# Two elementwise products of a chunked recurrence moved from GpSimd to VectorE

**Trace summary.** How to read it: one execution, slowest core, us unless ns; L and a number is a source line. 1 busy time by engine, 2 the same in 40 slices (tenths; PEclk the granted TensorE clock), 3 DMA queues, 4 the chain that set the end, 5 groups by cost and what they waited for, 6 DMA issues and landing times. The chain is left out here.

```text
span 2839.5 us, 48429 instructions
## 1 busy us (share of the span) xinstructions
PE 2726.6 (96%) x20434; PEld 2226.6 (78%) x20434; DVE 1513.2 (53%) x2273; ACT 1199.3 (42%) x1941; POOL 850.1 (30%) x476
## 2 busy tenths in 40 slices
PE   8989988999999999899989999999999999999999
PEld 6777877888888877778778888888787778888887
DVE  7565577357526475655863565364886543521120
ACT  5564665233212245645742332222545543442331
POOL 2343020024444423520200344443002224344433
PEclk9989999999999999899999999999999999999999
DMA  5102103333323331021033333232522223333322
GB/s 177 58 4 88 60 3 98 100 115 96 104 82 104 89 98 53 4 89 60 3 113 96 111 97 110 83 108 71 123 76 75 65 65 98 97 97 97 97 82 82
DMA packets 414585, 236.30 MB, mean 83 GB/s; under 512 B 24244, under 2 KB 404770, under 8 KB 413730
## 3 DMA queue, kind: packets, MB, share of 16 engines
q1 hardware_dynamic: 413490, 233.18, 28.2%
q10 hardware_dynamic: 880, 0.02, 0.0%
HBM read 226.88 MB, written 6.29 MB: 82 GB/s over the span
## 5 line engine op out<-in xcount | busy, mean ns | idle before, releaser
L2425 POOL TENSOR_TENSOR WLO<-RAW,WHI 128x1024 fp32r<-128x1024 f32 (+1 forms) x199 | 522.1, 2629 | 964.5 <-ACT WHI L2261 964.5
L146 PE MATMUL PS<-HHI,WHI 128*128 128x512 f32 x2016 | 795.8, 395 | 5.4 <-DVE WLO L3157 2.2
L147 PE MATMUL PS<-HLO,WHI 128*128 128x512 f32 x2016 | 787.2, 390 | 0.0
L148 PE MATMUL PS<-HHI,WLO 128*128 128x512 f32 x2016 | 786.7, 390 | 0.0
L146 PEld LDWEIGHTS PS<-HHI,WHI 128*128 128x128 f32 x2016 | 379.9, 188 | 98.1 <-issue 7.4
L147 PEld LDWEIGHTS PS<-HLO,WHI 128*128 128x128 f32 x2016 | 380.2, 189 | 80.3 <-issue 2.6
L148 PEld LDWEIGHTS PS<-HHI,WLO 128*128 128x128 f32 x2016 | 380.1, 189 | 79.8
L2261 ACT CAST WHI<-RAW 128x1024 fp32r<-128x1024 f32 (+1 forms) x202 | 221.7, 1102 | 508.4 <-PE PS L148 492.8
L2414 DVE TENSOR_TENSOR X<-X,PS 128x512 f32<-128x512 f32 x48 | 33.0, 688 | 334.1 <-PE PS L148 334.1
L3219 POOL TENSOR_TENSOR WLO<-RAW,WHI 128x1280 fp32r<-128x1280 f32 x31 | 91.3, 2947 | 317.7 <-ACT WHI L3102 317.7
L2397 DVE SCALAR_TENSOR_TENSOR ACC<-GP,PARS,ACC 128x512 f32<-128x512 f32 x88 | 163.0, 1853 | 3.1
(11 more groups left out here) (502 smaller groups left out, 4757.2 us busy)
## 6 DMA issues: line engine op xcount, KB each, us to landing
RAW<-in_w_up SPq DMA_DIRECT2D x88, 512.0 KB, 3.7
RAW<-in_w_mlp SPq DMA_DIRECT2D x64, 512.0 KB, 4.0
RAW<-in_w_in SPq DMA_DIRECT2D x46, 512.0 KB, 3.8
RAW<-in_w_down SPq DMA_DIRECT2D x32, 704.0 KB, 4.4
RAW<-in_w_in SPq DMA_DIRECT2D x20, 1024.0 KB, 5.0
RAW<-in_w_gate SPq DMA_DIRECT2D x32, 512.0 KB, 4.0
RAWQ<-in_w_in SPq DMA_DIRECT2D x24, 512.0 KB, 3.7
RAW<-in_w_out SPq DMA_DIRECT2D x24, 512.0 KB, 5.2
```

Of the source, the lines that this page charges most:

```text
L146: e.matmul(out, wh, xh, start=first and n == 0, stop=False)
L147: e.matmul(out, wh, xl, start=False, stop=False)
L148: last = e.matmul(out, wl, xh, start=False, stop=final and n == len(quads) - 1)
L2425: pool.tensor_tensor(slot(WLO, u), source(u), slot(WHI, u), ALU.subtract).then_inc(lo_s, 1)
```

**Starting point.**

- median of three runs: 2848.97 us (2845.37 to 2849.48)
- the profiled execution's own time: 2841.33 us
- its span in the trace: 2839.5 us
- TensorE matmul busy: 2726.6 us, 96%
- VectorE busy: 1513.2 us, 53%
- ScalarE busy: 1199.3 us, 42%
- GpSimd busy: 850.1 us, 30%

**Task.**

```python
def step(state, inp):
    q_n, k_n, i_n, b_n = inp
    dec = jnp.exp(jnp.where(incl, b_n[:, :, :, None, :] - b_n[:, :, None, :, :], -jnp.inf))
    att = jnp.einsum('bhtd,bhsd,bhtsd->bhts', q_n, k_n, dec)
    o = (jnp.einsum('bhtd,bhdv->bhtv', q_n * jnp.exp(b_n), state)
         + jnp.einsum('bhts,bhsv->bhtv', att, i_n))
    last = b_n[:, :, -1:, :]
    state = (state * jnp.exp(last[:, :, 0, :])[..., None]
             + jnp.einsum('bhsd,bhsv->bhdv', k_n * jnp.exp(last - b_n), i_n))
    return state, o
```

**Change tried.** The two functions leave GpSimd's list and join VectorE's. There the queries of chunk m (m of 1 to 3) are made for both lanes at level turn n = 1, after the gather of level 1; the keys of chunk m (m of 0 to 2) at n = 3 for lane 0 and at n = 4 for lane 1, each after the gather of that level. The wait of the keys for the scaling of the chunk before (`S["x"]`) is dropped, and one wait of the queries on `kd` is added.

```diff
             @block.gpsimd
             def _(pool):
-                def keys_decayed(m, d):
-                    pool.wait_ge(S["es"][d], m + 1)
-                    if m:
-                        pool.wait_ge(S["x"][1], 2 * m * LEVELS)
-                    if m == 2:
-                        pool.wait_ge(S["st"][d], 1)
-                    pool.tensor_tensor(kd_of(m, d), keys(m, d).rearrange("p (h n) -> p h n", h=4), B[d]["ES"][:, :, :], ALU.mult).then_inc(S["kd"][d], 1)
-
-                def queries_decayed(m, d):
-                    pool.wait_ge(S["e"][d], 8 * m + 4)
-                    if m == 3:
-                        pool.wait_ge(S["o"][d], 2)
-                    pool.tensor_tensor(qe_of(m, d), q_of(m, d), B[d]["E"][:, :, 0, :], ALU.mult).then_inc(S["qe"][d], 1)
-
                 for d in lanes:
                     pool.wait_ge(S["fh"][d], 1)
                     pool.tensor_tensor(B[d]["FL"][:, :], LF[:, row(0, d), :], B[d]["FH"][:, :], ALU.subtract).then_inc(S["fl"][d], 1)
-                for d in lanes:
-                    keys_decayed(0, d)
-                for m in range(1, CH):
-                    if m + 1 < CH:
-                        for d in lanes:
-                            keys_decayed(m, d)
-                    for d in lanes:
-                        queries_decayed(m, d)
...
+                def keys_decayed(m, d):
+                    dve.wait_ge(S["es"][d], m + 1)
+                    if m == 2:
+                        dve.wait_ge(S["st"][d], 1)
+                    dve.tensor_tensor(kd_of(m, d), keys(m, d).rearrange("p (h n) -> p h n", h=4), B[d]["ES"][:, :, :], ALU.mult).then_inc(S["kd"][d], 1)
+
+                def queries_decayed(m, d):
+                    dve.wait_ge(S["e"][d], 8 * m + 4)
+                    if m == 2:
+                        dve.wait_ge(S["kd"][d], 2)
+                    if m == 3:
+                        dve.wait_ge(S["o"][d], 2)
+                    dve.tensor_tensor(qe_of(m, d), q_of(m, d), B[d]["E"][:, :, 0, :], ALU.mult).then_inc(S["qe"][d], 1)
...
                         if n == 2 and m + 1 < CH:
                             for d in lanes:
                                 low(m + 1, d)
+                        if n == 1 and m:
+                            for d in lanes:
+                                queries_decayed(m, d)
+                        if n in (3, 4) and m + 1 < CH:
+                            keys_decayed(m, n - 3)
```

**Predicted.** TensorE was taken to bound the chunks' turns and VectorE the inside of the levels. Returned VectorE time counted 0 and late fourth heads 5.44 + 8.17 = 13.6 us, giving 2862.6 us from the median 2848.97, range 2852 to 2870.

**Outcome.** The kernel needs nearly the same time, 0.46% more.

The changed kernel takes 2860.81 us, median of 8 runs (2854.71 to 2867.14), against 2848.56 us for the kernel before on the same chip (8 runs, 2845.37 to 2850.4). The ratio is 1.0046 with an interval of 1.0033 to 1.0058: slower by 9.4 to 16.5 us. The profiled execution took 2864.29 us, with a span of 2862.5 us.

What follows compares the result with a forecast made beforehand.

Steps and rivals of the forecast that it cites:

- The bound: TensorE runs without a pause at the chunks' turns, VectorE sets the pace inside the levels, where added time is paid.
- What is removed: 24 products leave GpSimd; 19.5 us of VectorE's time come back, all at the turns, taken at 0.
- The hold-up: VectorE's copies at the turns, slowed beside GpSimd's products: 18.5 us lost, its removal worth 0, at most some 0.5.
- The first rival: At the turns, the hold-up of VectorE is on the path: faster by 5.1 us, or 9.9 with waits; chance 0.08.
- The wait on `kd`: ScalarE's lane 1 exponential into `ES` waits for VectorE's keys, delaying TensorE's fourth head in chunks 0 to 2: 13.6 us.
- What would show it: Signs: copies 1.85 us per chunk, products 0.69, fourth-head waits 1 to 2 in chunks 0 to 2, VectorE idle after copies.
- The queries: Two queries behind the gather of level 1 put 1.2 us ahead of level 3 in chunks 1 to 3, hidden in 3.
- the second rival: The late exponential is covered and only the queries count: +3.6 us, 2852.6, no change that can be told; chance 0.14.
- the late exponential: ScalarE's exponential into `ES` of lane 1 for the next chunk, waiting for lane 1's keys behind the gather of level 4.
- The clock rival: New pauses lower TensorE's granted clock in the four chunks that pause twice: 4 to 7 us more, 2867 to 2870; chance 0.12.
- The rule against the change: Skill rule to relieve a saturated VectorE, read as all 24 products landing on the path: 24 x 0.60 = 14.4 us.
- The base: 13.6 us added to the profiled 2841.33 gives 2854.9; to the runs' median 2848.97 it gives 2862.6.

Runs made afterwards that it cites:

- e_turns: The change with keys and queries of chunks 1, 2 at the turns, chunk 0's keys ahead of the first scaling: 2847.12 us, ratio 0.9996 to the kernel before.
- e_es2q: The change with a second place for `ES` and the queries of chunks 1 and 2 at the turns: 2847.67 us, ratio 1.0004 to the kernel before.
- e_lock: The kernel before with GpSimd's keys of chunks 1, 2 and all queries cut to 2 of 128 columns per head: 2846.0 us, ratio 0.9988.
- c_after3: The changed kernel, unaltered, traced again: 2861.33 us in the traced execution.
- c_after2: The changed kernel, unaltered, traced again: 2863.31 us in the traced execution.
- e_queries: The kernel before with the queries alone moved to VectorE, keys left on GpSimd: 2851.81 us, ratio 1.0023 to the kernel before.
- e_es2: The change with a second place for `ES` of chunks 1 and 3, VectorE's list untouched: 2851.56 us, ratio 1.0025 to the kernel before.
- c_after: The changed kernel again, unaltered, as a control: 2861.45 us against 2847.96, ratio 1.0046.
- c_before: The kernel before, unaltered, traced again: 2840.37 us in the traced execution.

**Why the prediction was right, by its steps.**

**The bound.** Right for the turns: e_turns put 16 products there at no cost that can be measured. Too wide for the levels: "time put on it inside the levels is paid" holds for the queries, ahead of level 3, but not as such. In e_es2q twelve keys stand inside the levels and are not paid; in the change they are, for the wait that hangs on them.

**What is removed.** The 1.85 us for eight copies stands in every chunk, and the turns kept their length (77.2 us for 77.4). The hold-up was taken at 0, at most 0.5 us; e_lock gave 0.9 to 6.0, not all of it surely the copies', and e_turns, which is rid of the hold-up too, gained nothing that can be told. The first rival (faster) needed more than 13.6 us of gain there. By the Trainium skill, page "SBUF — State Buffer", section "Who interferes with whom", GpSimd and VectorE lock each other out of their shared port pair; the copies agree (520 ns in the mean with GpSimd's products beside most of them, 218 without). That the lock was nearly all off the path here, e_lock shows.

**The wait on `kd`.** Right in mechanism, and in size but for the first pass's chunk 0. From the gather of level 1 to the fourth head the second pass took 7.66, 6.79 and 6.80 us in chunks 0 to 2 and now takes 8.94, 10.14 and 10.15: longer by 1.28, 3.35 and 3.35 where 1.34, 3.42 and 3.41 were expected. The first pass gives 1.55, 0.65 and 3.30 by the same reading, where 1.10, 0.98 and 3.36 were. The sum is 13.48 us for 13.6. The whole chunks are longer by 13.25 in this pair of traces. The 1.55 us of the first pass's chunk 0 are another thing: there TensorE did not wait for ScalarE at all, it came late behind a stretch at a granted clock of 0.50. In c_after3, which has 1.00 there, it waits 0.98 us and is 0.98 later than before. That the sum fits to 0.1 us is therefore in part luck. What repeats is the start in chunks 1 and 2: 10.14 to 10.18 us after the gather in both passes of all four traces of the change.

**What would show it.** The wait ahead of the fourth head was to be 1 to 2 us in each chunk; the first pass has 0, 1.60 and 0.76, the second 0.40, 0.68 and 1.60. The start was right, the wait was not, because TensorE often comes to this point late already: from level 3, and with a lower clock. In c_after2 and c_after3, which keep the full clock ahead of it in chunks 1 and 2, all eight waits there are 1.60 to 1.61 us. The products take 0.68 to 0.69 us. VectorE has its new idle time after the copies, but not for the decays of the next chunk: the 1.68 us ended with TensorE's level 6, the 1.85 and 1.99 with the states.

**The queries.** Taken at 1.2 us per chunk. Alone (e_queries) they cost 3.9 us in chunk 2 over both passes, 2.0 in each, and 6.5 us in all by the ratio, where the second rival had 3.6, which the interval of 3.1 to 9.7 still holds. The surplus in chunk 2 goes with the clock. In e_es2 the two passes differ in this: the same 6 us of chunk 2, from shortly ahead of level 3, in the second pass and in the first (the clock stands after the five busy times):

```profile
1415.00:1421.00 6.00, 4.68 (x144) 3.75 (x145) 6.00 (x18) 2.25 (x5) 0.00 (x0) 1.00 0.02 7
420.00:426.00 6.00, 5.09 (x138) 4.22 (x140) 6.00 (x18) 2.13 (x4) 0.00 (x0) 0.72 0.01 4
```

At 1.00 the fourth head comes 1.21 us later than before, as forecast, and the chunk is 0.55 us longer; at 0.72 it comes 2.41 us later, and the chunk is 1.96 us longer. In e_queries both passes have 0.72 there. While the keys were there this surplus did not matter, since the wait on `kd` ends later. The second rival (no change that can be told) falls with its premise, since the late exponential is not covered. Chunk 3 is covered as expected: from its gather of level 1 to the end the traces of before lie at 17.2 to 19.8 us, those after at 17.5 to 20.2.

**The clock rival.** Its mechanism came; its time did not by the medians, since 17.6 to 20.6 us lie above the interval of 9.4 to 16.5 (the few traced executions, some 21 us apart, would allow it). Inside the chunks the wait on `kd` covers a part. Half clock ahead of the fourth head costs nothing in chunks 1 and 2, where the start at 10.14 to 10.18 us after the gather is VectorE's to set; half clock behind it is paid. Chunk 2 of the second pass behind the fourth head, in c_after and in c_after3:

```profile
1434.40:1444.20 9.80, 9.80 (x262) 7.46 (x265) 7.19 (x26) 9.41 (x22) 0.00 (x0) 1.00 0.01 2
1434.20:1445.50 11.30, 11.29 (x259) 8.37 (x262) 7.17 (x26) 9.75 (x22) 0.00 (x0) 0.85 0.01 1
```

The chunk takes 19.96 us in the one and 21.48 in the other.

**The rule against the change.** The Trainium skill, page "Perfetto Trace Analysis", section "Optimizing Scalar/DVE Operations", speaks for moving work off a saturated VectorE. The same section adds that GpSimd and VectorE share a read port, so that moving work between these two might not help; the prediction leaves this half out. The direction of the first half held here, and the 14.4 us that the prediction put beside it came close, but by accident: e_turns and e_es2q put the same work on VectorE, e_es2q half of it inside the levels, at no cost that can be measured.

**The base.** The profiled time after, 2864.29 us, is 9.4 above the 2854.9 that the sum gave for a profiled execution, while the medians differ by 12.25, near the sum. Of the 23.0 us between the two spans 16.7 lie in the two passes and 6.2 outside them. Of the 16.7, 13.25 are the chunks named; the other 3.5 lie in the passes' starts and chunk 3, and repeated traces of one kernel differ there as much (chunk 3 of the second pass before: 17.17, 18.55 and 18.73).

**What to carry to other kernels.**

When work moves from one engine to another, look first at what its result or its input buffer releases: a product that was always early on an idle engine may keep a buffer occupied once it stands in a busy engine's list, and the cost is then that of the chain behind the buffer, not of the product. Put moved work where the new engine already waits for another; the same 24 products cost 13 us inside the levels and nothing that can be measured with 20 of them outside. Time given back to an engine counts only in stretches where somebody waits for it.

**What the runs showed of the hardware.**

Windows of 2 us in the change, chunk 1 of the second pass; the column after the busy times is TensorE's granted clock:

```profile
1403.87:1405.87 2.00, 1.76 (x69) 1.61 (x70) 2.00 (x6) 0.00 (x0) 0.00 (x0) 0.82 0.04 8
1405.87:1407.87 2.00, 2.00 (x9) 1.69 (x7) 2.00 (x8) 1.18 (x2) 0.00 (x0) 0.50 0.00 0
1407.87:1409.87 2.00, 2.00 (x69) 1.30 (x68) 2.00 (x6) 0.60 (x1) 0.00 (x0) 0.83 0.00 0
```

After the pauses of 1.66 and 0.21 us at level 3 the clock falls to 0.50, 1.2 of 2.4 GHz, and matmuls of `prepare` take 0.63 us where 0.39 to 0.40 is usual. In e_queries a pause of 1.17 us at level 3 of chunk 2 is followed by the same:

```profile
1415.38 0.46 PE L1635 MATMUL PS<-hX 128*32 128x32 f32 x32 [1.17 <-DVE hX L1802]
...
1418.83 0.63 PE L1594 MATMUL PS<-hFL,CR 128*128 128x512 f32 x1
```

Not every pause does this: the 1.60 us ahead of the fourth head at 1436.84 is followed by a clock of 1.00 over 12 us (the windows above). Nor does the same pause do it in every execution. In c_after2 level 3 of the same chunk starts after 1.68 us, the clock stays at 1.00, and TensorE, which is early now, waits 1.61 us for the fourth head:

```profile
1403.60 0.46 PE L1624 MATMUL PS<-hX 128*32 128x32 f32 x32 [1.68 <-DVE hX L1791]
...
1411.24 0.50 PE L1596 MATMUL PS<-CR,hFH 128*128 128x512 f32 x1 [1.61 <-ACT RAW L1720]
...
1405.58:1407.58 2.00, 1.87 (x70) 1.27 (x68) 2.00 (x8) 0.85 (x2) 0.00 (x0) 1.00 0.00 0
```

Of the four traces of the change, two have the half clock behind this pause and two do not. So the length of the pause alone does not decide it; what does stays open here.

TensorE also pauses at level 3 with no engine to wait for: in c_before, the kernel without the change, it stands still for 1.57 us at the same place, and the profile names no releaser. That is why the reading of the queries rests on the waits that VectorE ended, 1.9 to 2.8 us in the three traces before and 6.5 to 7.4 in the four after.

Also open is why the traces after hold 6 us more outside the two passes. Part of it is seen in the clock: in the 10 us behind the first pass it is 0.66 in the change's trace and 1.00 in before's, but two of the four traces after have 1.00 there as well. The runs of the change lie 12 us apart, and go with the clock that the whole run was granted: 0.978 and 0.979 for the two slowest, 0.983 and 0.984 for the three fastest.
